# Next pair's token gather split across the two halves of the down projection

## The chip, the cores and the metric

One core of a Trainium2 chip runs the whole program. The metric is device time in microseconds (us), the median of a few runs of one kernel; lower is better. The engines are TensorE (PE in the profile; PEld is its weight load), VectorE (DVE), ScalarE (ACT), GpSimd (POOL) and SyncE (SP), and 16 DMA engines move data between HBM and on-chip memory.

## The reference

The kernel computes one decoder layer for 256 tokens of width 1024: two attention branches, then a mixture of experts, then a gated embedding and a norm. Only the mixture of experts is touched. Its core, cut down:

```
logits = xf @ w_router + b_router                  # 32 experts
top_val, top_idx = lax.top_k(logits, 4)            # 4 experts per token
gu  = xb @ w_gate_up[e] + b_gate_up[e]             # xb: the tokens of expert e; 1024 x 2048 weights
glu = minimum(gu[:, ::2], 7); lin = clip(gu[:, 1::2], -7, 7)
act = glu * sigmoid(1.702 * glu) * (lin + 1)
y   = act @ w_down[e] + b_down[e]                  # 1024 x 1024 weights
out = segment_sum(y * weight, token)
```

All of it is in float32, so an expert's weights are 12 MB and the 32 experts' 403 MB.

## The kernel before

The experts are taken in 16 pairs, numbered 0 to 15. Each expert of a pair has 64 token slots, so a pair fills 128 columns or rows. One pass of the loop over pairs `p` on TensorE does, in this order:

1. `gate_up_pair(p)`: the bias of each of four PSUM banks (`bias`, banks 4 to 7, L1553), then the gate-and-up product (L1613) with the gathered tokens `xg` as the stationary operand and the streamed weights moving. VectorE and ScalarE make `act` from it.
2. `scatter_pair(p - 1)` (L1584): the result of the pair before goes back to its tokens in banks 0 to 3.
3. `act_transposes(p, 0)` and `(p, 1)` (L1664) into banks 4 and 5, which ScalarE saves as `actT` (L693).
4. The down projection into banks 6 and 7: `down_wide` for pairs 5 to 11 (L1693), `down_pair` for the others (L1712), `down_last` for pair 15. It has two steps, `q` = 0 and 1, each over half of the contraction. Between them stands `comb_transpose` (L1572) into bank 5, whose copy to `combT` by VectorE (L1147) is counted in `ct_saved`. In step 1 bank 6 (`n` = 0) is finished before bank 7 (`n` = 1) is begun.
5. `gather` (L1545) for the next pair: 16 products of 128 x 128, eight into bank 4 and eight into bank 5, with columns of the activations `h` as stationary operand and the one-hot table `hot` moving. `save_gathered` on VectorE (L1175) then multiplies each bank by the norm's gain and writes half of `xg`. For pairs 5 to 12 the columns of `h` are taken at twice the stride (`by_wide_rows`), for the others by `by_rows`.

VectorE copies bank 6 and bank 7 to `Y` (L1150, counted in `y_saved`) before `save_gathered`, and the biases of the next pair go to banks 6, 7, 4, 5 in that order.

Weights come in units through a ring of ten buffers of 2 MB (`slot0` to `slot3` and `down_slot`), which all the DMA work of the expert part uses. SyncE alone issues them, strictly in order, in one loop; before each unit it waits until the unit that used the buffer before has been read. In pairs 5 to 12 two buffers are taken as one unit of 4096 KB for gate and up (four units a pair), and in pairs 5 to 11 also for down (two units a pair). The buffers of the last step of down become free with the second count of `dn_done`, by the last product into bank 7:

```
            elif step < dn_steps(p) - 1:
                eng.wait_ge(unit_used, ahead + gu_steps(p) + step)
            else:
                eng.wait_ge(dn_done, DN * (p + 1))
```

In a wide pair there is one step of loads for down, so both its units wait for that count. By the ring's order they are taken over by a gate-and-up unit and by the first down unit of the next pair but its gate-and-up work. The unit after these waits for the first half of the next pair's gate-and-up.

Of the kernel before, what the change touches and what calls it, by code (L numbers as in the profile page):

```python
# [42 lines left out]
FT = FF // P  # L43
# [11 lines left out]
PAIRS = E // 2  # L55
# [99 lines left out]
        RANK[_name] = _r + 1  # L155

PROJ_PAIR = 12
ADD_PAIR = 6
WIDE_FROM = 5
def wide(p, kind="gu"):  # L160
# [67 lines left out]
def build(nc, a, out):  # L228
    ctx = ExitStack()
    with ctx:  # L230
# [644 lines left out]
        def _(dve):  # L875
# [236 lines left out]
            def pair(p):  # L1112

                def clip_chunk(n):
                    dve.wait_ge(gu_done, GU * p + (n + 1))
                    if GU * p + n >= 2:
                        dve.wait_ge(sig_done, GU * p + n - 1)
                    clip(bank[4 + n], act_chunk(n), n % 2, clipped)

                def gate_chunk(n):  # L1120
                    dve.wait_ge(sig_done, GU * p + (n + 1))
                    v.tensor_tensor(act_chunk(n), act_chunk(n), ex[n % 2], ALU.mult).then_inc(act_made, 1)

                if p:
                    dve.wait_ge(ct_done, p)
                for half in range(2):
                    s = slice(SLOTS * half, SLOTS * (half + 1))
                    ins = one_hot([comb[:, t, s] for t in range(TT)], lambda t: col(posm, t, 2 * p + half),
                                  lambda t: col(wr, t, 2 * p + half))
                ins.then_inc(comb_made, 1)  # L1130
                if p + 1 < PAIRS:
                    dve.wait_ge(gather_done, 2 * p + 2)
                    pair_hot(p + 1)
                clip_chunk(0)
                clip_chunk(1)
                gate_chunk(0)
                clip_chunk(2)
                gate_chunk(1)
                clip_chunk(3)
                gate_chunk(2)  # L1140
                gate_chunk(3)
                if p + 1 < PAIRS:
                    pair_picker(p + 1)
                if p == 0:
                    save_gathered(1, (0, 1))
                dve.wait_ge(ct_done, p + 1)
                v.tensor_copy(combT, bank[5][:, 0:T]).then_inc(ct_saved, 1)  # L1147
                for n in range(DN):
                    dve.wait_ge(dn_done, DN * p + (n + 1))
                    v.tensor_copy(Y[:, CHUNK * n:CHUNK * (n + 1)], bank[6 + n][:, :]).then_inc(y_saved, 1)  # L1150
                if p == PROJ_PAIR:
                    for n in (2, 3):
                        dve.wait_ge(proj_done, n + 1)
                        v.tensor_copy(proj[:, 1, 512 * (n - 2):512 * (n - 1)], bank[4 + n][:, :]).then_inc(proj_dve, 1)
                if 0 < p < PAIRS - 1:
                    save_gathered(p + 1, (4, 5))

            def make_jobs():
# [9 lines left out]
                v.tensor_copy(jobs_i[:, :], jobf).then_inc(jobs_made, 1)  # L1168


            def save_gathered(p, banks):

                for n in range(2):
                    dve.wait_ge(gather_done, 2 * p + n + 1)
                    v.tensor_tensor(xg[:, 4 * n:4 * n + 4], bank[banks[n]][:, :].rearrange("p (k s) -> p k s", k=4),  # L1175
                                    gain_of(p)[:, 4 * n:4 * n + 4].unsqueeze(2).to_broadcast([P, 4, P]), ALU.mult).then_inc(xg_saved, 1)
# [118 lines left out]
        def _(pe):  # L1295
# [241 lines left out]
            pe.wait_ge(sel_made, 2)  # L1537
            mm(b[:, 0:E], tri[:, 0:P], sel[:, 1], start=False, stop=True).then_inc(unit_done, 1)

            def gather(done, banks, columns):  # L1540

                for n in range(2):
                    for i in range(4):
                        for t in range(TT):
                            last = mm(bank[banks[n]][:, i * P:(i + 1) * P], h[:, t, columns(4 * n + i)], hot[:, t],  # L1545
                                      start=(t == 0), stop=(t == TT - 1))
                    last.then_inc(done, 1)
# [53 lines left out]
            def gate_up_pair(p):  # L1601

                r, steps = rows_per(p), gu_steps(p)

                def rows_at(m, j, half):
                    if ("gu", p, m, half) == OUTSIDE:
                        return outside[j]
                    return slot_of("gu", p, m, half)[:, 2 * FF * j:2 * FF * (j + 1)]

                def piece(n, m, j):  # L1610
                    for half, c in enumerate(AB):
                        w = rows_at(m, j, half)
                        last = mm(bank[4 + n][c, :], xg[:, r * m + j, c], w[:, CHUNK * n:CHUNK * (n + 1)],  # L1613
                                  start=False, stop=(m == steps - 1 and j == r - 1), skip_group_check=True)
                    return last

                if p:
                    pe.wait_ge(ind_made, p + 1)
                if p == PROJ_PAIR + 1:
                    pe.wait_ge(proj_dve, 2)  # L1620
                if p == 0:
                    pe.wait_ge(xg_saved, 1)
                else:
                    for n in (0, 1, 2, 3) if p == 1 else (2, 3, 0, 1):
                        if n < 2:
                            pe.wait_ge(ct_saved, p)
                            pe.wait_ge(xg_saved, 2 * p + n + 1)
                        else:
                            pe.wait_ge(y_saved, DN * (p - 1) + n - 1)
                        bias(bank[4 + n], n, AB)  # L1630
                for m in range(steps):
                    fine = ld_fine["gu", m] if p == PAIRS - 1 and ("gu", m) in FINE else None
                    if not fine:
                        ring_landed(pe, "gu", p, m)
                    if p == 0 and m == GU_STEPS // 2:
                        pe.wait_ge(xg_saved, 2)
                    if m < steps - 1:
                        for j in range(r):
                            if fine:
                                pe.wait_ge(fine[j], 32)  # L1640
                            for n in range(GU):
                                last = piece(n, m, j)
                            if ("gu", p, m) in HALF and j == 0:
                                last.then_inc(half_used, 1)
                        last.then_inc(unit_used, 1)
                    if p == 0 and m == 1:
                        transpose_weights()
                for n in range(GU):
                    if fine and n == 2:
                        pe.wait_ge(ct_saved, p)  # L1650
                        scatter_to(0)
                        scatter_to(2)
                    if fine and n % 2 == 0:
                        pe.wait_ge(fine[n // 2], 32)
                    for j in range(r):
                        last = piece(n, steps - 1, j)
                    last.then_inc(gu_done, 1)
# [24 lines left out]
            def down_wide(p):  # L1682

                ring_landed(pe, "dn", p, 0)
                for q in range(2):
                    pe.wait_ge(at_saved, 2 * p + q + 1)
                    if q:
                        pe.wait_ge(comb_made, p + 1)
                        comb_transpose(bank[5], ct_done)
                    ks = range(4 * q, 4 * q + 4)  # L1690
                    for k, n in [(k, n) for n in range(DN) for k in ks] if q else [(k, n) for k in ks for n in range(DN)]:
                        for half, c in enumerate(AB):
                            last = mm(bank[6 + n][c, :], actT[:, k, c],  # L1693
                                      slot_of("dn", p, 0, half)[:, D * k + CHUNK * n:D * k + CHUNK * (n + 1)],
                                      start=(k == 0), stop=(k == FT - 1), skip_group_check=True)
                        if k == FT - 1:
                            last.then_inc(dn_done, 1)

            def down_pair(p):

                for q in range(DN_STEPS):
# [6 lines left out]
                            p_transposes()  # L1708
                    order = [(j, n) for n in range(DN) for j in range(4)] if q and p else [(j, n) for j in range(4) for n in range(DN)]
                    for j, n in order:  # L1710
                        for half, c in enumerate(AB):
                            last = mm(bank[6 + n][c, :], actT[:, 4 * q + j, c],  # L1712
                                      slot_of("dn", p, q, half)[:, D * j + CHUNK * n:D * j + CHUNK * (n + 1)],
# [4 lines left out]
                            last.then_inc(dn_done, 1)  # L1718
                    if not q:
                        last.then_inc(unit_used, 1)  # L1720

            def down_last(p):

# [70 lines left out]
            for p in range(PAIRS):  # L1794
# [22 lines left out]
                if p == PROJ_PAIR:  # L1817
# [5 lines left out]
                            pe.wait_ge(y_saved, DN * p + n - 1)  # L1823
                        projection(n)
                    pe.wait_ge(proj_act, 2)
                if 0 < p < PAIRS - 1:
                    pe.wait_ge(hot_made, p + 2)
                    pe.wait_ge(ct_saved, p + 1)
                    gather(gather_done, (4, 5), by_wide_rows if wide(p + 1) else by_rows)
# [85 lines left out]
```

## Time and profile before

| | |
|---|---|
| median of 3 runs | 1177.66 us (1177.57 to 1177.96) |
| profiled execution, its own time | 1177.69 us |
| its span, first to last instruction | 1175.7 us |
| PE busy / DVE busy / ACT busy | 97% / 24% / 10% |
| DMA rate, mean over the span | 377 GB/s |
| HBM read | 441.22 MB |

The span leaves out some 2.0 us of the time. Busy shares are averages over stages with different limits. In a timeline a number in brackets is the idle time of the engine before that row, and what ended it.

### The profile page before, as it was taken

How to read it: one execution, taken by the hardware profiler on the slowest of the kernel's cores; microseconds unless marked ns; L12 is line 12 of the kernel's file. 1: busy time of each engine (PE TensorE's matmuls, PEld its weight loads, DVE VectorE, ACT ScalarE, POOL GpSimd, SP SyncE). 2: the span in 40 equal slices, each digit the busy share in tenths (PEclk: the TensorE clock that was granted, in tenths of full speed). 3: DMA queues.
4: the chain of work that ended last, by engine and by line, in shares of the span. 5: the costliest groups of instructions: out<-in, count | busy, mean ns of one | idle time of the engine just before them, and what ended most of it. 6: DMA issues, size and time to landing. Idle time of an engine off the chain costs nothing.

```text
span 1175.7 us, 12321 instructions
## 1 busy us (share of the span) xinstructions
PE 1145.2 (97%) x5336; PEld 574.5 (49%) x5336; DVE 276.3 (24%) x735; ACT 112.4 (10%) x238; POOL 1.4 (0%) x8
## 2 busy tenths in 40 slices
PE   9999999999999999989999999999999999999997
PEld 8868886643343443534444344444444444434344
DVE  3124312334212131202121212121212111312124
ACT  1024410200000000000000000000000010000022
POOL 0000000000000000000000000000000000000000
PEclk9999999999999999989999999999999999999999
DMA  9833349599999999999999999999999999999980
GB/s 344 332 144 144 143 175 399 214 395 418 427 428 427 426 428 427 435 433 429 430 431 424 432 431 430 432 431 431 430 432 429 423 427 425 428 427 426 415 337 37
DMA packets 40664, 443.10 MB, mean 377 GB/s; under 512 B 5128, under 2 KB 9888, under 8 KB 19872
## 3 DMA queue, kind: packets, MB, share of 16 engines
q1 hardware_dynamic: 40272, 441.99, 89.7%
q8 instruction: 44, 0.72, 0.2%
q10 hardware_dynamic: 304, 0.28, 0.1%
q14 instruction: 12, 0.10, 0.0%
q0 software_dynamic: 32, 0.01, 0.0%
HBM read 441.22 MB, written 1.05 MB: 376 GB/s over the span
## 4 chain that ended last, share of the span: by engine, by line
PE 79%; DMA 19%; ACT 1%; issue 0%; DVE 0%; SPq 0%; POOL 0%; DVEq 0%; POOLq 0%
PE bank L1613 27%; DMA slot<-in_w_gate_up 12%; PE bank L1317 11%; PE bank L1693 8%; PE bank L1712 7%; PE bank L1545 5%; PE bank L1584 4%; DMA slot<-in_w_down 3%; PE bank L1460 2%; PE bank L1863 2%; DMA down_slot<-in_w_gate_up 2%; PE bank L1553 2%; DMA down_slot<-in_w_down 2%; PE bank L1727 1%; PE bank L1325 1%; ACT gates L693 1%
## 5 line engine op out<-in xcount | busy, mean ns | idle before, releaser
L1613 PE MATMUL bank<-slot,gates 128*64 128x512 f32 x1648 | 429.3, 598 | 10.9 <-DMA slot<-in_w_gate_up 9.7
L1613 PEld LDWEIGHTS bank<-slot,gates 128*64 128x64 f32 x1648 | 141.7, 138 | 245.4 <-issue 243.3
L1613 PE MATMUL bank<-down_slot,gates 128*64 128x512 f32 x384 | 148.3, 598 | 2.7 <-DMA slot<-in_w_gate_up 2.7
L1100 DVE TENSOR_SCALAR xnT<-bank 128x256 f32<-128x256 f32 x64 | 27.2, 425 | 348.7 <-PE bank L1613 348.3
L1693 PE MATMUL bank<-slot,gates 128*64 128x512 f32 x320 | 99.1, 595 | 2.8 <-ACT gates L693 1.0
L1712 PE MATMUL bank<-slot,gates 128*64 128x512 f32 x432 | 99.2, 595 | 2.1 <-ACT gates L693 2.1
L805 ACT ACTIVATE xnT<-xnT 128x256 f32<-128x256 f32 x64 | 26.7, 417 | 772.2 <-DVE xnT L1100 772.2
L1545 PEld LDWEIGHTS bank<-xnT,h 128*128 128x128 f32 x480 | 87.3, 267 | 11.8 <-issue 11.8
L1545 PE MATMUL bank<-xnT,h 128*128 128x128 f32 x480 | 90.0, 346 | 0.0
L1317 PE MATMUL bank<-xnT,slot 128*128 128x256 f32 x384 | 83.5, 379 | 0.0
L1317 PEld LDWEIGHTS bank<-xnT,slot 128*128 128x128 f32 x384 | 72.8, 190 | 10.3 <-issue 0.5
L1613 PEld LDWEIGHTS bank<-down_slot,gates 128*64 128x64 f32 x384 | 46.1, 138 | 62.7 <-issue 62.6
L1712 PEld LDWEIGHTS bank<-slot,gates 128*64 128x64 f32 x432 | 33.9, 137 | 57.5 <-issue 57.5
L1584 PE MATMUL bank<-branches,small 128*128 128x512 f32 x128 | 59.7, 605 | 0.0
L1693 PE MATMUL bank<-down_slot,gates 128*64 128x512 f32 x128 | 56.6, 595 | 1.2 <-DMA slot<-in_w_down 0.9
L1693 PEld LDWEIGHTS bank<-slot,gates 128*64 128x64 f32 x320 | 31.4, 137 | 42.4 <-issue 42.4
L1150 DVE COPY branches<-bank 128x512 f32<-128x512 f32 x32 | 22.1, 692 | 103.4 <-PE bank L1712 47.7
L1147 DVE COPY small<-bank 128x256 f32<-128x256 f32 x16 | 6.8, 425 | 159.4 <-PE bank L1572 159.4
L1584 PEld LDWEIGHTS bank<-branches,small 128*128 128x128 f32 x128 | 22.8, 190 | 35.1 <-issue 34.6
L1175 DVE TENSOR_TENSOR gates<-bank,small 128x512 f32<-128x512 f32 x32 | 22.1, 692 | 68.6 <-PE bank L1545 66.6
L693 ACT ACTIVATE gates<-bank 128x512 f32<-128x512 f32 (+2 forms) x49 | 27.0, 585 | 80.3 <-PE bank L1664 61.7
L1553 PE MATMUL bank<-b_gate_up,xnT 32*64 32x512 f32 x256 | 31.6, 611 | 0.0
(236 smaller groups left out, 760.4 us busy)
## 6 DMA issues: line engine op xcount, KB each, us to landing
slot<-in_w_gate_up SPq DMA_DIRECT2D x26, 4096.0 KB, 27.6
slot<-in_w_gate_up SPq DMA_DIRECT2D x42, 2048.0 KB, 23.6
slot<-in_w_down SPq DMA_DIRECT2D x25, 2048.0 KB, 26.3
slot<-in_w_down SPq DMA_DIRECT2D x10, 4096.0 KB, 24.3
down_slot<-in_w_gate_up SPq DMA_DIRECT2D x12, 2048.0 KB, 29.6
down_slot<-in_w_gate_up SPq DMA_DIRECT2D x6, 4096.0 KB, 26.9
slot<-in_w_gate_up SPq DMA_DIRECT2D x18, 1024.0 KB, 12.3
down_slot<-in_w_down SPq DMA_DIRECT2D x4, 4096.0 KB, 28.4
```

The costliest lines, as they stand in the source:

```text
L693: return nc.scalar.activation(o, i, ACT.Copy, scale=scale)
L805: nc.scalar.activation(ex[n % 2], glu[n % 2], ACT.Sigmoid, scale=ALPHA).then_inc(sig_done, 1)
L1100: v.tensor_scalar(glu[b], psum[:, 0:CHUNK:2], LIMIT, None, ALU.min).then_inc(clip_sem, 1)
L1317: last = mm(b[:, n * T:(n + 1) * T], w[:, k, c:c + P], src[:, k], start=(k == 0), stop=(k == tiles - 1))
L1460: last = mm(b[:, 0:c1 - c0], gates[:, k, tok(t)], W[3][:, k, c0:c1], start=(k == 0), stop=(k == KT - 1))
L1545: last = mm(bank[banks[n]][:, i * P:(i + 1) * P], h[:, t, columns(4 * n + i)], hot[:, t], start=(t == 0), stop=(t == TT - 1))
L1553: mm(b[c, :], ind[c32, c], bgu[c32, :], start=True, stop=False, skip_group_check=True)
L1584: return mm(bank[n][:, :], combT[:, tok(n // 2)], Y[:, 512 * (n % 2):512 * (n % 2 + 1)], start=first, stop=False, skip_group_check=True)
L1613: last = mm(bank[4 + n][c, :], xg[:, r * m + j, c], w[:, CHUNK * n:CHUNK * (n + 1)], start=False, stop=(m == steps - 1 and j == r - 1), sk ...
L1693: last = mm(bank[6 + n][c, :], actT[:, k, c], slot_of("dn", p, 0, half)[:, D * k + CHUNK * n:D * k + CHUNK * (n + 1)], start=(k == 0), sto ...
L1712: last = mm(bank[6 + n][c, :], actT[:, 4 * q + j, c], slot_of("dn", p, q, half)[:, D * j + CHUNK * n:D * j + CHUNK * (n + 1)], start=(q == ...
L1863: last = mm(gate_bank[n][:, 0:c1 - c0], hn3T[:, k, tok(t)], w_gate[k // 4][:, k % 4, c0:c1], start=(k == 0), stop=(k == KT - 1))
```

## The change

For pairs 1 to 11, 13 and 14 the gather for the next pair no longer stands behind the down projection. Its half for bank 4 stands between the two steps of down, ahead of `comb_transpose`, and its half for bank 5 stands in the second step, between the products into bank 6 and those into bank 7. Pair 12 (`PROJ_PAIR`) keeps its gather at the end. VectorE saves the bank-4 half ahead of the first copy to `Y` and the bank-5 half ahead of the second. The biases of the next pair go to banks 4, 5, 6, 7, except after pair 12.

```
+def gathers_within_down(p):
+    return 0 < p < PAIRS - 1 and p != PROJ_PAIR
...
                 for n in range(DN):
+                    if gathers_within_down(p):
+                        save_gathered(p + 1, (4, 5), (n,))
                     dve.wait_ge(dn_done, DN * p + (n + 1))
...
-                if 0 < p < PAIRS - 1:
+                if p == PROJ_PAIR:
                     save_gathered(p + 1, (4, 5))
...
-                    for n in (0, 1, 2, 3) if p == 1 else (2, 3, 0, 1):
+                    for n in (2, 3, 0, 1) if p == PROJ_PAIR + 1 else (0, 1, 2, 3):
...
                     for k, n in [(k, n) for n in range(DN) for k in ks] if q else [(k, n) for k in ks for n in range(DN)]:
+                        if (k, n) == (FT // 2, 1) and gathers_within_down(p):
+                            pe.wait_ge(ct_saved, p + 1)
+                            gather_part(p + 1, 1)
                         for half, c in enumerate(AB):
...
+                    if not q and gathers_within_down(p):
+                        pe.wait_ge(hot_made, p + 2)
+                        gather_part(p + 1, 0)
...
                     for j, n in order:
+                        if q and (j, n) == (0, 1) and gathers_within_down(p):
+                            pe.wait_ge(ct_saved, p + 1)
+                            gather_part(p + 1, 1)
...
                     if not q:
                         last.then_inc(unit_used, 1)
+                        if gathers_within_down(p):
+                            pe.wait_ge(hot_made, p + 2)
+                            gather_part(p + 1, 0)
...
-                if 0 < p < PAIRS - 1:
+                if p == PROJ_PAIR:
                     pe.wait_ge(hot_made, p + 2)
                     pe.wait_ge(ct_saved, p + 1)
                     gather(gather_done, (4, 5), by_wide_rows if wide(p + 1) else by_rows)
```

On TensorE, from the transposes of pair 7 to the gate-and-up of pair 8, there stood (`xnT` holds `hot`, `comb` and the bias picker, `gates` holds `xg` and `actT`; a pair's columns of 64 are its two experts):

```order
L1664 MATMUL bank<-cmain,branches 128x128 x8
L1693 MATMUL bank<-slot,gates 64x512 x16
L1572 MATMUL bank<-cmain,xnT 128x128 x2
L1693 MATMUL bank<-slot,gates 64x512 x16
L1545 MATMUL bank<-xnT,h 128x128 x16
L1553 MATMUL bank<-b_gate_up,xnT 64x512 x8
L1613 MATMUL bank<-slot,gates 64x512 x32
```

and with the change there stands, in the same place:

```order
L1673 MATMUL bank<-cmain,branches 128x128 x8
L1705 MATMUL bank<-slot,gates 64x512 x16
L1554 MATMUL bank<-xnT,h 128x128 x8
L1581 MATMUL bank<-cmain,xnT 128x128 x2
L1705 MATMUL bank<-slot,gates 64x512 x8
L1554 MATMUL bank<-xnT,h 128x128 x8
L1705 MATMUL bank<-slot,gates 64x512 x8
L1562 MATMUL bank<-b_gate_up,xnT 64x512 x8
L1622 MATMUL bank<-slot,gates 64x512 x32
```

No product is added or removed; all 16 of the gather now stand ahead of the last eight of the down projection. On VectorE, from the last step of one pair to the first tables of the next, there stood (with what each waits for):

```order
L1147 COPY small<-bank 128x256 [waits comb_transposed]
L1150 COPY branches<-bank 128x512 [waits down_done] x2
L1175 TENSOR_TENSOR gates<-bank,small 128x512 [waits gather_done] x2
L1081 TENSOR_SCALAR xnT<-cmain,xnT 128x64 [waits comb_transposed]
L1081 TENSOR_SCALAR xnT<-cmain,xnT 128x64 x3
```

and now there stands:

```order
L1151 COPY small<-bank 128x256 [waits comb_transposed]
L1181 TENSOR_TENSOR gates<-bank,small 128x512 [waits gather_done]
L1156 COPY branches<-bank 128x512 [waits down_done]
L1181 TENSOR_TENSOR gates<-bank,small 128x512 [waits gather_done]
L1156 COPY branches<-bank 128x512 [waits down_done]
L1085 TENSOR_SCALAR xnT<-cmain,xnT 128x64 [waits comb_transposed]
L1085 TENSOR_SCALAR xnT<-cmain,xnT 128x64 x3
```

The last operation that the next pair's biases wait for was the save of the gather's second half; it is now the copy of bank 7.

## Rows read from the trace of the kernel before

**Rows 1.** The page: its first line, and the chain that ended last.
```profile
span 1175.7 us, 12321 instructions
...
PE 79%; DMA 19%; ACT 1%; issue 0%; DVE 0%; SPq 0%; POOL 0%; DVEq 0%; POOLq 0%
```

**Rows 2.** Busy time by stretch: us, engines, PE clock, DMA share, GB/s.
```profile
240.00:500.00 260.00, 255.82 (x1250) 105.09 (x1246) 69.84 (x211) 13.77 (x30) 0.00 (x0) 1.00 1.01 426
500.00:540.00 40.00, 34.91 (x135) 12.86 (x136) 6.47 (x17) 1.67 (x4) 0.00 (x0) 0.87 1.00 431
540.00:755.00 215.00, 213.48 (x985) 96.22 (x985) 39.32 (x103) 9.35 (x20) 0.00 (x0) 1.00 1.00 430
755.00:1120.00 365.00, 354.25 (x1650) 150.57 (x1646) 75.91 (x195) 20.58 (x44) 0.00 (x0) 1.00 1.00 427
1140.00:1160.00 20.00, 20.00 (x54) 9.33 (x53) 9.29 (x30) 6.26 (x16) 0.00 (x0) 1.00 0.06 27
```

**Rows 3.** Waits of TensorE: us in total, times, longest us.
```profile
PE bank L1613 <- DMA slot<-in_w_gate_up: 12.4, 8, 3.8
...
PE bank L1693 <- DMA slot<-in_w_down: 1.8, 2, 0.9
```

**Rows 4.** SyncE's issues by time, pairs 6 to 8: start, us, count.
```profile
580.48 14.49 SPq L563 DMA_DIRECT2D slot<-in_w_gate_up  x3
619.20 0.33 SPq L563 DMA_DIRECT2D down_slot<-in_w_gate_up  x1
619.57 23.45 SPq L563 DMA_DIRECT2D slot<-in_w_down  x2
...
656.80 0.43 SPq L563 DMA_DIRECT2D down_slot<-in_w_gate_up  x1
675.75 0.33 SPq L563 DMA_DIRECT2D slot<-in_w_gate_up  x1
...
713.35 19.28 SPq L563 DMA_DIRECT2D slot<-in_w_gate_up  x2
```

**Rows 5.** Single issues to landing, windows at 594.6, 619.1, 619.5 and 642.6 us.
```profile
slot<-in_w_gate_up SPq DMA_DIRECT2D x1, 4096.0 KB, 34.1
...
down_slot<-in_w_gate_up SPq DMA_DIRECT2D x1, 4096.0 KB, 19.2
...
slot<-in_w_down SPq DMA_DIRECT2D x1, 4096.0 KB, 28.5
...
slot<-in_w_down SPq DMA_DIRECT2D x1, 4096.0 KB, 15.1
```

**Rows 6.** The boundary of pairs 6 and 7, by time: start, us, operation.
```profile
618.13 0.59 PE L1693 MATMUL bank<-down_slot,gates 128*64 128x512 f32 x1
...
618.56 0.59 PE L1693 MATMUL bank<-down_slot,gates 128*64 128x512 f32 x1
...
619.09 7.73 PE L1545 MATMUL bank<-xnT,h 128*128 128x128 f32 x32
...
619.21 0.69 DVE L1150 COPY branches<-bank 128x512 f32<-128x512 f32 x1 [2.74 <-PE bank L1693]
...
626.75 2.02 PE L1553 MATMUL bank<-b_gate_up,xnT 32*64 32x512 f32 x16
```

**Rows 7.** Issue to landing with nothing ahead, windows at 223.5 and 92.8 us.
```profile
slot<-in_w_down SPq DMA_DIRECT2D x1, 2048.0 KB, 7.8
...
slot<-in_w_branch SPq DMA_DIRECT2D x1, 4096.0 KB, 14.0
```

**Rows 8.** Issue to landing, windows at 656.7 and 713.3 us.
```profile
down_slot<-in_w_gate_up SPq DMA_DIRECT2D x1, 4096.0 KB, 30.1
...
slot<-in_w_gate_up SPq DMA_DIRECT2D x1, 4096.0 KB, 32.2
```

**Rows 9.** A narrow boundary, pairs 14 and 15.
```profile
1080.55 4.04 PE L1545 MATMUL bank<-xnT,h 128*128 128x128 f32 x32
```

**Rows 10.** The last pair: TensorE's last gate-and-up wait, SyncE's issues for it.
```profile
1107.79 3.65 PE L1613 MATMUL bank<-slot,gates 128*64 128x512 f32 x16 [0.50 <-DMA slot<-in_w_gate_up]
...
1060.81 34.05 SPq L589 DMA_DIRECT2D slot<-in_w_gate_up  x8
```

More of the change, by code:

```diff
@@ L1168, in make_jobs, with save_gathered @@
                 v.tensor_copy(jobs_i[:, :], jobf).then_inc(jobs_made, 1)
-            def save_gathered(p, banks):
-                for n in range(2):
+            def save_gathered(p, banks, parts=range(2)):
+                for n in parts:
                     dve.wait_ge(gather_done, 2 * p + n + 1)
@@ L1538, in _, with gather_part, gather @@
             mm(b[:, 0:E], tri[:, 0:P], sel[:, 1], start=False, stop=True).then_inc(unit_done, 1)
-            def gather(done, banks, columns):
-                for n in range(2):
+            def gather_part(p, n):
+                gather(gather_done, (4, 5), by_wide_rows if wide(p) else by_rows, (n,))
+            def gather(done, banks, columns, parts=range(2)):
+                for n in parts:
                     for i in range(4):
```

## The prediction

> **What bounds the kernel now.** I read four views, in this order. The page first: its chain that ended last is TensorE for 79% and a DMA for 19% [rows 1], which looks like a kernel bound by TensorE. The busy times by stretch contradict that. From 240 to 1120 us the 16 DMA engines are busy for all of the time at 426 to 431 GB/s; only behind the last weights are they idle [rows 2]. So the chain names TensorE for long stretches because a buffer's release starts each transfer, but the transfer then queues. The waits of TensorE come third: in the two largest groups it waits 14.2 us in ten places for gate-and-up and down weights, at most 3.8 us at a time [rows 3]. TensorE is a little faster than the stream and is stopped whenever it catches up. The last such stop for gate and up is 0.50 us long, at 1107.79 us [rows 10]; behind it nothing that the change touches remains. The end is thus set by when the last weights land, and that is set by the stream, as long as SyncE keeps it fed.
>
> Whether it is fed is the fourth view, the single issues. A 4096 KB unit issued at about 594.5 us (the last of three that SyncE's row covers up to 594.97 us) lands 34.1 us later, at 628.6 [rows 4, 5]. The units issued at 619.20 and 619.57 land at 638.4 and 648.1, and the one at 642.70 (the second of the row that ends at 643.02) at 657.8 [rows 4, 5]. The landings are 9.7 to 9.8 us apart however long each unit queued: the slowest of the 16 DMA engines never pauses, and its pace, 9.7 us a unit, is the pace of the kernel. What matters in the change is how much of this queue is left when SyncE issues the next unit.
>
> **The change part by part.** *TensorE's work.* The gather is 16 products in 32 records, 7.66 us from 619.09 to 626.75 at a wide boundary and 4.0 us at a narrow one [rows 6, 9]. It is moved whole, so its work stays. Eight boundaries have the wide gather (pairs 4 to 11), five the narrow one. Down's records start in pairs 0.43 us apart; the step from down to the gather takes 0.53, a cost of 0.10 us for a change of shape [rows 6]. Between down and gather or transpose there were two such steps a pair and there still are two, since the bank-4 half now leans on the transpose; one step back into down is added, and a step from down to the biases takes the place of one from the gather. I put both together at 0.1 us a pair, between nothing and twice the 0.10, so 1.3 us over 13 pairs (bounds 0 and 2.6). TensorE stops for the stream 14.2 us, so this is absorbed, at 0 us on the path. Only in pairs 5 to 8, where it does not stop, could 0.2 us arrive at pair 6's issue.
>
> *The waits.* Before, the last biases needed the save of the bank-5 half, 0.69 us of VectorE as its neighbours of that size; TensorE had no idle time there, so nothing is there to gain. Now bank 7's bias needs the copy of bank 7. That copy starts 0.12 us behind the next TensorE instruction and takes 0.69 [rows 6]. In front of the bias stand those of banks 4, 5 and 6; all four take 2.02 us, so three are 1.5 us of cover for 0.8 us. Cost nothing; without the cover it would be 0.8 us a pair. The bank-5 half needs the copy of the combine table, which has the products into bank 6 as cover, eight pairs of records, 3.4 us. The bank-4 save comes between that copy and down's first count, idle time of VectorE, which is busy 24% of the span. The bank-4 half needs the one-hot table, made some tens of us earlier.
>
> *What is late next: the release of down's buffers.* The second count of down comes when the last product into bank 7 is done. With all 16 gather products ahead of it, it comes 7.7 us later in a wide boundary, 4.0 in a narrow one, while the next pair's gate-and-up starts when it did. SyncE waits there, at 619.20 us for pair 6, with two units of 4096 KB behind the wait, and the next one is not issued before 642.70 [rows 4], so SyncE's order delays no others. At 619.20 the queue still holds work until 628.6, which is 9.4 us. The delayed issue comes at 626.9. How long a fresh unit needs beyond its 9.7 us when nothing is ahead has two rows: 7.8 us for 2048 KB of down weights, whose share of the pace is 4.9, leaves 2.9; 14.0 us for 4096 KB of another matrix leaves 4.3 [rows 7]. I take 2.9, as the same weights into the same ring. Then the unit lands at 626.9 + 9.7 + 2.9 = 639.5 in place of 638.4: **a loss of 1.1 us of stream** in pair 6. By 4.3 the loss is 2.5 us; if only part of the start-up counts, because other DMA engines of the 16 still work, it is nothing. The Trainium skill, "DMA: Bandwidth & Descriptors", section "Anatomy of one DMA", gives a transfer a fixed cost of about 2.0 us beside its bytes, mostly the receipt at its end; by that the loss would be 0.3 us and the time 1178.0. The trace's 2.9 is larger, and the sum goes by it.
>
> *The same for the other pairs.* Pair 7: the unit issued at 656.80 lands at 686.9, and down's wait ends at 675.75, so 11.2 us are left against 7.7 + 2.9 = 10.6 [rows 4, 8]. Pair 8: 713.35 + 32.2 = 745.6 against an issue at 732.3 (SyncE's row from 713.35 ends at 732.63), so 13.3 us are left [rows 4, 8]. Each us lost in pair 6 adds to what is left in the later ones. The narrow pairs lose only 4.0 us. Pair 14's release moves from 1080.5 to 1084.5 [rows 9], and SyncE is busy until 1094.86 issuing gate-and-up weights [rows 10], so down's come no later. So one place pays, once.
>
> **The sum.** The profiled execution took 1177.69 us against a median of 1177.66, so no correction. 1177.7 + 0 (TensorE) + 0 (waits) + 1.1 (stream, pair 6) = 1178.8 us, 0.09% more. What a measurement of this kernel can tell from no change is about 0.2%, 2.4 us.
>
> **The rivals.**
> *Nothing is lost.* The queue bridges the delay because the start of a new unit overlaps the end of the one before in each DMA engine. For it: the landings stay 9.7 us apart at 642.70, where 5.4 us were left. Against it: here only 1.7 us are left at the new issue. Time 1177.7, within 0.2% too.
> *The queue runs dry for longer (other side).* Place: pair 6's down. Price: each us that its release comes later than 625.7, or that start-up costs above 2.9, is a us of the end. It decides from 2.4 us on, that is with start-up at 4.2, near the 4.3 of the second row: 1180.2 to 1180.3. The same happens if TensorE reaches pair 6 later. From 500 to 540 us its granted clock is 0.87, a mix of 2.4 and 1.2 GHz, after it stood idle for weights [rows 2, 3]: 0.13 of 40 us is 5.2 us of its work. TensorE does not stop again before 755, so another dip of that size would go straight into the issue of pair 6: up to 1184. The kernel before has 6.5 us of spare there (9.4 less 2.9) and does not feel it; the new one has none.
> *The gather's place pays.* If TensorE bound the kernel and the saves stopped it, hiding 0.69 us at 13 boundaries would be worth 9.0 us: 1168.7. The clock's dip could vanish too. Against it: TensorE has no idle time at that place to give back (the biases start as the gather ends [rows 6]), and a faster TensorE only stops longer for weights. So its chance is small and its price is not taken into the range.
>
> **How the numbers follow.** Forecast of a small loss, 0.5 to 2.3 us: 0.45. Nothing lost: 0.30. Dry for longer: 0.18. Faster: 0.07. So faster 0.07, same 0.75, slower 0.18. The likeliest own range is 1178.2 to 1180.0. The range for 8 in 10 reaches below to 1176.6, for the spread between builds about no loss, and above to 1181.2, to take in the 4.3 us start-up with a part of TensorE's added steps.
>
> **What would show it.** In the profile after: TensorE's waits for weights still 13 to 17 us in total; the gather's time unchanged; pair 6's release near 627 us and the landing behind it more than 9.7 us, by about 1, after the one before; all later landings and the stop near 1108 us later by the same amount; no idle time of TensorE ahead of the biases. The prediction is wrong if landings spread at several pairs, if TensorE waits for a copy, or if the waits for weights shrink while the time falls.

## The result and the profile after

The changed kernel takes 1179.82 us (median of 17 runs, 1179.22 to 1181.24) against 1177.53 us (1177.15 to 1177.96): 2.3 us more, ratio 1.0019 with a 95% interval of 1.0012 to 1.0025. It is slower, by an amount just under the 2.4 us that the prediction called telling. The profiled execution took 1181.24 us, the longest of the 17, so its late landings are read against its own course and not as the median's loss. Its first page line and the chain that ended last:

```profile
span 1179.3 us, 12295 instructions
...
PE 79%; DMA 19%; ACT 1%; issue 0%; DVE 0%; SPq 0%; DVEq 0%
```

The chain has the same shares as before [rows 1], although the time has grown: shares of a chain do not show a loss of this size. The busy times by stretch (columns as in [rows 2]) show where:

```profile
240.00:500.00 260.00, 256.35 (x1252) 104.79 (x1248) 69.43 (x211) 13.76 (x30) 0.00 (x0) 1.00 1.01 426
500.00:540.00 40.00, 34.74 (x133) 11.99 (x133) 6.03 (x16) 1.67 (x4) 0.00 (x0) 0.83 1.00 430
540.00:755.00 215.00, 213.26 (x981) 95.14 (x981) 39.38 (x105) 9.34 (x20) 0.00 (x0) 1.00 0.99 424
755.00:1120.00 365.00, 353.32 (x1646) 149.62 (x1644) 72.42 (x188) 19.55 (x42) 0.00 (x0) 1.00 1.00 427
```

Only the stretch from 540 to 755 us lost more than 1 GB/s, 430 to 424. That is 1.4% of 215 us, 3.0 us of stream. Inside it, around the end of pair 6's down projection, three short stretches of the kernel after:

```profile
600.00:627.00 27.00, 26.66 (x114) 15.09 (x114) 2.40 (x4) 1.09 (x2) 0.00 (x0) 1.00 0.95 410
627.00:630.00 3.00, 3.00 (x22) 0.61 (x20) 2.17 (x8) 0.00 (x0) 0.00 (x0) 1.00 0.63 175
630.00:645.00 15.00, 15.00 (x72) 5.03 (x70) 0.31 (x2) 0.00 (x0) 0.00 (x0) 1.00 0.97 418
```

and of the kernel before:

```profile
600.00:627.00 27.00, 26.67 (x121) 15.06 (x125) 2.64 (x5) 1.09 (x2) 0.00 (x0) 1.00 1.00 430
627.00:630.00 3.00, 3.00 (x22) 0.71 (x12) 2.33 (x9) 0.00 (x0) 0.00 (x0) 1.00 1.04 448
```

From 627 to 630 us the DMA share is 0.63 and the rate 175 GB/s, where they were 1.04 and 448. TensorE is busy nearly throughout in both. Microsecond by microsecond, after:

```profile
626.00:627.00 1.00, 1.00 (x8) 0.33 (x6) 0.00 (x0) 0.00 (x0) 0.00 (x0) 1.00 0.38 164
627.00:628.00 1.00, 1.00 (x10) 0.22 (x12) 0.17 (x1) 0.00 (x0) 0.00 (x0) 1.00 0.00 0
628.00:629.00 1.00, 1.00 (x14) 0.19 (x4) 1.00 (x4) 0.00 (x0) 0.00 (x0) 1.00 1.32 360
```

These views count a packet where it starts. Between 627 and 628 us no packet of weights starts at all. The same moment by time (start, us, operation), after:

```profile
620.20 4.00 PE L1554 MATMUL bank<-xnT,h 128*128 128x128 f32 x16
...
627.72 1.94 PE L1562 MATMUL bank<-b_gate_up,xnT 32*64 32x512 f32 x16
627.83 0.33 SPq L567 DMA_DIRECT2D down_slot<-in_w_gate_up  x1
627.83 0.69 DVE L1156 COPY branches<-bank 128x512 f32<-128x512 f32 x1 [2.90 <-PE bank L1705]
```

The biases start 0.11 us before the copy of bank 7 and are not interrupted. What answers to SyncE's issue at 619.20 [rows 4] now stands at 627.83. SyncE's issues around it, after:

```profile
581.59 14.16 SPq L567 DMA_DIRECT2D slot<-in_w_gate_up  x3
...
628.20 15.71 SPq L567 DMA_DIRECT2D slot<-in_w_down  x2
...
657.68 0.43 SPq L567 DMA_DIRECT2D down_slot<-in_w_gate_up  x1
684.50 0.33 SPq L567 DMA_DIRECT2D slot<-in_w_gate_up  x1
```

and single issues to their landing, read at 595.4, 627.8, 628.3, 643.6, 657.8 and 684.5 us:

```profile
slot<-in_w_gate_up SPq DMA_DIRECT2D x1, 4096.0 KB, 33.2
...
down_slot<-in_w_gate_up SPq DMA_DIRECT2D x1, 4096.0 KB, 13.5
...
slot<-in_w_down SPq DMA_DIRECT2D x1, 4096.0 KB, 22.9
...
slot<-in_w_down SPq DMA_DIRECT2D x1, 4096.0 KB, 17.2
...
down_slot<-in_w_gate_up SPq DMA_DIRECT2D x1, 4096.0 KB, 32.2
...
slot<-in_w_gate_up SPq DMA_DIRECT2D x1, 4096.0 KB, 15.1
```

The last issue of the row from 581.59 is at 595.32 and lands at 628.5. The next one, at 627.83, lands at 641.3: 12.8 us later and not 9.7. This is 2.9 us behind the landing at 638.4 of before [rows 5]. The two after it land at 651.1 and 660.8, again 9.7 apart, 3.0 behind. Pair 7 pays nothing: its release at 684.50 stands 5.4 us ahead of the landing of the unit issued at 657.68 (689.9), and its own unit lands at 699.6, 9.7 later. TensorE's last stop for gate and up, 0.50 us at 1107.79 before [rows 10], and its waits in total (us, times, longest) after:

```profile
1111.48 3.65 PE L1622 MATMUL bank<-slot,gates 128*64 128x512 f32 x16 [1.58 <-DMA slot<-in_w_gate_up]
```

```profile
PE bank L1622 <- DMA slot<-in_w_gate_up: 14.7, 9, 3.9
...
PE bank L1705 <- DMA slot<-in_w_down: 1.8, 2, 0.9
```

The stop is 3.7 us later, of which 3.0 had arisen by pair 6. The distance of the two traces is not constant in between, because in both of them single units land late although the queue is full. The unit that the kernel before issued at 732.30 lands at 756.2, 10.6 us after the one ahead of it (713.35 and 32.2 us, [rows 8]); the one that the kernel after issued at 830.7 lands at 866.4, 11.4 us after the one ahead (issued at 830.3, 24.7 us). Their times to landing, read at 732.2 and 830.7 us:

```profile
slot<-in_w_gate_up SPq DMA_DIRECT2D x1, 4096.0 KB, 23.9
...
slot<-in_w_gate_up SPq DMA_DIRECT2D x1, 4096.0 KB, 35.8
```

What delays these is open. They make a difference of about 1 us between two single profiles a weak sign. The two groups of waits grow from 14.2 us [rows 3] to 16.5. TensorE waits longer for weights that come later.

### The profile page after: what moved, and what is told of

Same layout as the page of the kernel before. It is cut to its first block, busy times and chain, and to the rows that moved or that the text cites. A ratio compares the mean times of both kernels' runs of the same rounds, so it can differ in the third digit from the quotient of the medians.

```text
span 1179.3 us, 12295 instructions
## 1 busy us (share of the span) xinstructions
PE 1146.6 (97%) x5336; PEld 571.7 (48%) x5336; DVE 274.9 (23%) x735; ACT 112.3 (10%) x238; POOL 1.4 (0%) x8
## 4 chain that ended last, share of the span: by engine, by line
PE 79%; DMA 19%; ACT 1%; issue 0%; DVE 0%; SPq 0%; DVEq 0%
PE bank L1622 27%; DMA slot<-in_w_gate_up 12%; PE bank L1323 11%; PE bank L1705 8%; PE bank L1730 7%; PE bank L1554 6%; PE bank L1593 4%; DMA slot<-in_w_down 4%; PE bank L1466 2%; PE bank L1884 2%; PE bank L1562 2%; DMA down_slot<-in_w_down 2%; DMA down_slot<-in_w_gate_up 1%; PE bank L1748 1%; PE bank L1331 1%; ACT gates L697 1%
## 5 line engine op out<-in xcount | busy, mean ns | idle before, releaser
L1554 PE MATMUL bank<-xnT,h 128*128 128x128 f32 x480 | 93.5, 349 | 0.0
## 6 DMA issues: line engine op xcount, KB each, us to landing
slot<-in_w_gate_up SPq DMA_DIRECT2D x18, 1024.0 KB, 12.5
```

## The experiments

In each, the time is set against the kernel before, measured beside it on the same chip. "Left" below is the time from an issue to the landing of the unit ahead of it. Three theories stand: A, the stream runs dry once, at pair 6; B, TensorE's added changes of shape reach the end; C, every late release costs a little.

**Pair 6 alone.**
```
-    return 0 < p < PAIRS - 1 and p != PROJ_PAIR
+    return 0 < p < PAIRS - 1 and p == 6
```
(the gather, saves and order of biases stay as before at the other boundaries)

> The gather for pair 7 alone is moved into pair 6's down projection; at the other twelve boundaries everything stands as in the kernel before. Theory A (the stream runs dry once, behind pair 6's late release): the whole loss stays, 2 to 3 us over the kernel before, ratio about 1.002, and the landing behind pair 6's release comes 12.5 to 13 us after the one before it instead of 9.7. Theory B (TensorE's added changes of shape, 0.12 us at each of 13 boundaries, reach the end): 0.1 us, ratio 1.0001. Theory C (many small losses of the stream, one at each late release): about a thirteenth to a fifth of the loss, under 0.5 us.

Measured 1179.74 us against 1177.88, ratio 1.0016 (1.0007 to 1.0025). That is 1.9 us more, just under the 2 to 3 of theory A: one boundary of thirteen holds nearly the whole loss. B and C, with at most 0.5 us, lie outside the interval and fall as its main cause. The issue of pair 6's release, and single issues to landing at 594.8 and 627.3 us, in this kernel:

```profile
627.24 0.33 SPq L567 DMA_DIRECT2D down_slot<-in_w_gate_up  x1
```

```profile
slot<-in_w_gate_up SPq DMA_DIRECT2D x1, 4096.0 KB, 34.2
...
down_slot<-in_w_gate_up SPq DMA_DIRECT2D x1, 4096.0 KB, 13.8
```

The unit ahead was issued at 594.7 and landed at 628.9, so 1.7 us were left; the next lands at 641.0, 12.1 later. The expectation had asked for 12.5 to 13.

**All but pair 6.**
```
+    return 0 < p < PAIRS - 1 and p not in (6, PROJ_PAIR)
```

> The change at all boundaries but that of pair 6, whose gather stays behind down. Theory A: the time of the kernel before, within 0.6 us, ratio 1.0000 to 1.0005, all landings 9.7 us apart. Theory B: twelve thirteenths of the added steps, 1.5 us, if they reach the end, ratio 1.0013 to 1.0018. Theory C: most of the loss stays, ratio about 1.0017.

Measured 1178.88 us (1177.39 to 1180.08) against 1177.88, ratio 1.0008 (0.9999 to 1.0017): more than A allowed, and short of B. The interval holds no change, so by the time alone it decides nothing. The landings suggest a reason. SyncE's issues in pair 7 of this kernel:

```profile
657.31 0.44 SPq L567 DMA_DIRECT2D down_slot<-in_w_gate_up  x1
684.12 0.33 SPq L567 DMA_DIRECT2D slot<-in_w_gate_up  x1
```

and their times to landing, read at 657.4 and 684.2 us:

```profile
down_slot<-in_w_gate_up SPq DMA_DIRECT2D x1, 4096.0 KB, 30.1
...
slot<-in_w_gate_up SPq DMA_DIRECT2D x1, 4096.0 KB, 13.7
```

657.31 + 30.1 = 687.4, so 3.3 us are left at 684.12, and the unit lands at 697.8, 10.4 after the one ahead. Pair 7 loses 0.7 us once pair 6 does not lose first, so the landings were not all 9.7 apart, as A had expected. That these 0.7 us are the 1.0 of the median is not shown. In this profile TensorE's last stop for gate and up comes 0.5 us later than before, and the landing behind pair 6's release was 0.5 us later already (638.8 against 638.4):

```profile
1108.30 3.65 PE L1622 MATMUL bank<-slot,gates 128*64 128x512 f32 x16 [0.90 <-DMA slot<-in_w_gate_up]
```

**Half of the gather at all boundaries.** The bank-4 half stays between the steps of down; the bank-5 half and its save go back behind it.
```
-                        if (k, n) == (FT // 2, 1) and gathers_within_down(p):
-                            pe.wait_ge(ct_saved, p + 1)
-                            gather_part(p + 1, 1)
...
+                if gathers_within_down(p):
+                    pe.wait_ge(ct_saved, p + 1)
+                    gather_part(p + 1, 1)
```

> At all 13 boundaries only the bank-4 half of the gather is moved between the steps of down; the bank-5 half stays behind down, with its save behind the last copy and the biases in the order of before. The release comes 3.9 us later instead of 7.7. Theory A: pair 6's issue at about 623.5 us leaves 5 us of queue, more than a start-up of 3.8 us, so nothing is lost: ratio 1.0000 to 1.0005. Theory B: nearly as many changes of shape as in the full change, so 1 us or more, ratio 1.001. Theory C: half of the loss, ratio 1.001.

Measured 1178.14 us against 1177.88, ratio 1.0002 (0.9993 to 1.0011). The release of pair 6 and its time to landing:

```profile
623.66 0.33 SPq L567 DMA_DIRECT2D down_slot<-in_w_gate_up  x1
```

```profile
down_slot<-in_w_gate_up SPq DMA_DIRECT2D x1, 4096.0 KB, 15.3
```

It lands at 639.0; the unit ahead of it (issued at 595.2, 34.0 us) at 629.2. With 5.6 us left the landings are 9.7 or 9.8 apart, as before. The time alone does not separate no loss from the 1 us of theories B and C, since the interval reaches to 1.0011; the landing does.

**The whole change, with pair 6's extra work in pair 4.**
```
-ADD_PAIR = 6
+ADD_PAIR = 4
```

> The changed kernel, with the 5.9 us of TensorE work that adds down's biases and the residual rows to banks 0 to 3 done in pair 4 instead of pair 6. Nothing else moves. Theory A: TensorE reaches pair 6's release about 6 us earlier (about 622 us) and the queue still holds 6 us or more, while in pair 4 the added work is absorbed by the 7 us that TensorE stands waiting for weights at 480 to 520 us: the loss is gone, ratio 1.0000 to 1.0005. Theory B: TensorE does the same work, ratio 1.0019 as the changed kernel. Theory C: one release of thirteen is mended, the loss stays above 1.5 us.

Measured 1177.87 us against 1177.88, ratio 0.9999 (0.9990 to 1.0008). The loss is gone with all 13 gathers moved. Pair 6's release in this kernel:

```profile
622.39 0.33 SPq L567 DMA_DIRECT2D down_slot<-in_w_gate_up  x1
```

It comes 5.4 us earlier than in the changed kernel, with 6.7 left (the unit ahead was issued at 595.0 and took 34.1 us). B and C, with 1.0019 and over 1.5 us, lie outside the interval. The bias rows' work was what made pair 6 the tight one.

**Pair 6 alone, with three quarters of the gather ahead.** Four of the bank-5 products go behind down.
```
-                            gather_part(p + 1, 1)
+                            gather_columns(p + 1, range(0, 2))
...
+                if gathers_within_down(p):
+                    gather_columns(p + 1, range(2, 4)).then_inc(gather_done, 1)
```

> Only pair 6, with the bank-4 half and four of the eight bank-5 products ahead of the last products of down, the other four behind them. The release comes 5.8 us later (about 625.2 us) and some 3.4 us of queue are left. Theory A with a start-up of 3.8 to 4.1 us, as the two runs with a dry queue showed it: a loss of 0.4 to 0.7 us, ratio 1.0003 to 1.0006, and a landing 10.1 to 10.4 us after the one before. With a start-up of 2.9 us, as predicted: no loss at all. Theory B: 0.1 us.

Measured 1177.99 us against 1177.64, ratio 1.0002 (0.9993 to 1.0011). The time cannot tell 0.35 us from none. Its release, and single issues to landing at 594.5 and 625.1 us:

```profile
625.03 0.33 SPq L567 DMA_DIRECT2D down_slot<-in_w_gate_up  x1
```

```profile
slot<-in_w_gate_up SPq DMA_DIRECT2D x1, 4096.0 KB, 34.1
...
down_slot<-in_w_gate_up SPq DMA_DIRECT2D x1, 4096.0 KB, 13.9
```

594.4 + 34.1 = 628.5 leaves 3.4 us; the unit lands at 638.9, 10.5 after it, where 10.1 to 10.4 were expected. The start-up (issue to landing, less 9.7) is 4.2 here and not 2.9.

**Pair 6 alone, later still.** The bank-5 half is computed twice.
```
                             pe.wait_ge(ct_saved, p + 1)
+                            gather_once_more(p + 1)
                             gather_part(p + 1, 1)
```

> Only pair 6, with the whole gather ahead of the last products, and its bank-5 half computed twice there (the second overwrites the first with the same values), so that the release comes 3.9 us later again, 11.6 us in all. Theory A: the queue is dry 2.3 us before the issue, the loss is 3.9 + 2.3 = 6.2 us, ratio 1.0053, one us for each us of delay beyond the first run's. Theory B (TensorE's time itself): 3.9 us more than the kernel before plus 0.1, ratio 1.0034.

Measured 1184.05 us (5 runs) against 1177.64, ratio 1.0052 (1.0038 to 1.0065): 6.4 us, where A had 6.2 and B 4.0. The interval, about 4.5 to 7.7 us, leaves B out. From the first run to this one TensorE's work grows by 3.9 us and the loss by 4.5; in the profiles the release comes 4.6 us later (631.88 against 627.24). Its release, and the times to landing at 595.7 and 631.9 us:

```profile
631.88 0.33 SPq L567 DMA_DIRECT2D down_slot<-in_w_gate_up  x1
```

```profile
slot<-in_w_gate_up SPq DMA_DIRECT2D x1, 4096.0 KB, 34.7
...
down_slot<-in_w_gate_up SPq DMA_DIRECT2D x1, 4096.0 KB, 13.7
```

The unit ahead landed at 630.3, 1.6 us before the issue; the next landing is 15.2 us behind it, a loss of 5.5 at this place in this execution.

**All but pairs 6 and 7.**
```
+    return 0 < p < PAIRS - 1 and p not in (6, 7, PROJ_PAIR)
```

> As the second run, with pair 7's gather left behind down as well. Theory A: the 1.0 us of the second run came from pair 7's release, which had 3.3 us of queue left; without it ratio 1.0000 to 1.0004. Theory B: 11 of 13 boundaries keep their added changes of shape, ratio 1.0008 as the second run.

Measured 1177.74 us (1177.29 to 1178.61) against 1177.64, ratio 1.0000 (0.9991 to 1.0009). Eleven boundaries moved cost nothing that can be measured. This fits pair 7 as the source of the 1.0 us of the run with twelve, but the intervals of the two runs overlap, so it does not prove it.

**The kernel before, with less work for TensorE.**
```
-                if p == ADD_PAIR:
-                    add_bias_of_down()
-                    add_rows()
```

This kernel leaves out down's biases and the residual rows, so its result is not the layer's. In the kernel before the two take TensorE 5.9 us, from 594.07 to about 600:

```profile
594.07 2.33 PE L1777 MATMUL bank<-small,gates 32*128 32x256 f32 x16
596.33 3.70 PE L1784 MATMUL bank<-h,cmain 128*128 128x512 f32 x8
```

> The kernel before with 5.9 us of TensorE's work left out in pair 6: down's biases and the residual rows are not added to the result. The stream of weights is the same. If the stream sets the end: ratio 0.9998 to 1.0003. If TensorE set it, 5.9 us less: ratio 0.995.

Measured 1177.72 us against 1177.64, ratio 1.0001 (0.9992 to 1.0010). TensorE's waits in this kernel:

```profile
PE bank L1613 <- DMA slot<-in_w_gate_up: 15.3, 8, 3.8
PE bank L1693 <- DMA slot<-in_w_down: 5.1, 5, 1.4
```

They add up to 20.4 us against 14.2 [rows 3]: 6.2 us more waiting for 5.9 us less work. This shows that the stream and not TensorE's work sets the end.

Together, for the issue of pair 6's release. The first three columns are read from one profiled execution each, the last from the medians:

| kernel | left, us | to landing, us | behind the unit ahead, us | against before, us |
|---|---|---|---|---|
| before | 9.4 | 19.2 | 9.7 | 0 |
| changed, bias rows in pair 4 | 6.7 | 16.4 | 9.7 | 0.0 |
| half ahead, all pairs | 5.6 | 15.3 | 9.7 | +0.3 |
| three quarters, pair 6 | 3.4 | 13.9 | 10.5 | +0.35 |
| whole, pair 6 | 1.7 | 13.8 | 12.1 | +1.9 |
| the change | 0.7 | 13.5 | 12.8 | +2.3 |
| half again, pair 6 | -1.6 | 13.7 | 15.2 | +6.4 |

The time to landing falls with what is left until it meets a floor of 13.5 to 13.9 us, which is 9.7 us of bytes and 3.8 to 4.2 us of start-up. With 5.6 us left or more nothing is lost, with 3.4 us 0.8 us are; from there on each us of delay costs about one.

## Why the prediction was right or wrong

*The bound* was right. The stream sets the end; 5.9 us less of TensorE's work changed the time by 0.1 us. That the slowest DMA engine "never pauses" was too strong: some landings are 10.6 us apart in the same trace, with a full queue.

*TensorE's added steps* were put at 0.1 us a pair and absorbed. Down's first product of pair 6 starts at 605.45 us and that of pair 7 at 662.12 in the chain of the kernel after, 56.67 us, against 56.55 before (604.68 to 661.23): 0.12 us. The run without pairs 6 and 7 shows them absorbed. *The waits* cost nothing, as said: the biases run on while bank 7 is copied. TensorE's waits for weights are 16.5 us in total, inside the 13 to 17 that were named as a sign. Another sign did not come as written: the later landings are not all later by the same amount.

*What is late next* was named rightly, with its place: the release at pair 6, predicted at 626.9 us and seen at 627.83. The 0.9 us have two parts. TensorE began pair 6's down 0.8 us later than before (605.45 against 604.68) in this execution; the added step is 0.1. The 0.8 us were there ahead of pair 6. Later weights or a lower granted clock near 520 us can have made them, and no run separates the two.

*The size* is where the sum was wrong. The term "a loss of 1.1 us of stream" was mis-sized, at half of the 2.3 us that were measured: 2.9 us of start-up were taken from a 2048 KB load of down weights, because they were the same weights into the same ring. The dry issues of 4096 KB took 13.5 to 13.9 us, 3.8 to 4.2 above the pace, beside the other row's 4.3, which was of the same size and stood in the prediction as the far end. With 4.0 and the release as predicted the term is 7.7 + 4.0 - 9.4 = 2.3 us, and the sum 1180.0, next to the measured 1179.8. So close an agreement is partly luck: the start-up is now fitted to these runs, and in the one profile of the changed kernel the place cost 3.1 us (12.8 less 9.7). The 1.7 us that were to be left at the issue came out as 1.7 in the run with pair 6 alone and as 0.7 in the change. The Trainium skill, "DMA: Bandwidth & Descriptors", section "Anatomy of one DMA", fits a fixed cost of about 2.0 us to transfers that GpSimd issues. The prediction applied it to SyncE's loads, which gave 0.3 us. The five dry or nearly dry issues here, at 3.8 to 4.2, do not agree with it for a 4096 KB load of SyncE, and the measurement decides.

*The other pairs.* "Each us lost in pair 6 adds to what is left in the later ones" held: pair 7 had 5.4 us left in the change and lost nothing, and 3.3 us left without pair 6's loss and landed 0.7 late. That pair 7 would pay by itself was not predicted, since 11.2 against 10.6 left it 0.6 us; with 4.0 of start-up it is short by 0.5. The same mis-sized term is behind both.

*The rivals.* That nothing is lost fell, since the interval of the time leaves out 1. The rival of a longer dry queue had the mechanism's price right: it put the turning point at 4.2 us of start-up for 2.4 us, and start-up was 4.0. What the likeliest case and this rival called two cases is one, and the measured loss of 2.3 us lies on the border between them. That it fell just inside the likeliest case is luck, since the start-up behind that case was 1.1 us too short.

Open: why the profiled execution ends 1.4 us above the median, and why single units land late behind a full queue. The 17 runs of the changed kernel spread over 2.0 us. The 17 of the kernel before spread over 0.8 us, but the 27 of it beside the later experiments over 1.9 (1177.09 to 1178.94), so a wider spread of the changed kernel is not shown. The granted clock from 500 to 540 us, a mix of 2.4 and 1.2 GHz, is 0.83 after, 0.87 before and 0.91 in the profile with pair 6 alone, whose down projection of pair 6 starts at 605.45, 604.68 and 604.87 us. The lowest clock has the latest start, but the highest has not the earliest. No run separates the clock from other causes.

## What to carry to other kernels

When a stream of loads is the bound, price a reordering by what it does to the releases of buffers: take the landing of the unit ahead, subtract the time of the issue, and compare it with the start-up, here 4 us. Work moved ahead of the last reader of a buffer is a delay of the next load even if the computing engine's time stays the same. Take a start-up from a load of the same size, and look for other work in the tight place: here moving 5.9 us of it two pairs earlier removed the whole loss.

## What the runs showed of the hardware

A load of 4096 KB issued onto a queue with less than 3.5 us left lands 13.5 to 13.9 us after its issue in five cases (13.5, 13.7, 13.7, 13.8, 13.9), no matter whether 3.4 us were left or the unit ahead had landed 1.6 us before. With 5.6 to 9.4 us left at pair 6's release, its landing follows the one ahead by the pace of 9.7 us. The least that was left without a loss is 4.8 us: in the kernel after, two units issued at 538.65 and 565.47 us (times to landing below) land at 570.2 and 579.9.

```profile
slot<-in_w_gate_up SPq DMA_DIRECT2D x1, 4096.0 KB, 31.6
...
slot<-in_w_gate_up SPq DMA_DIRECT2D x1, 4096.0 KB, 14.5
```

One part of the start-up can be seen: after the issue at 627.83 no packet of weights starts until about 628.8, 1.0 us later. This line has the window from 628.5 to 629.5 us in 40 slices, with the first packets in the twelfth:

```profile
DMA  0000000000099999900990909000000900000000
```

The rival of no loss rested on the DMA engines that finish early taking up the new unit. They do so. In the run with three quarters ahead (issue at 625.03, the unit ahead landed at 628.5) the packets that start fall off and are back before that landing:

```profile
624.00:625.00 1.00, 1.00 (x7) 0.19 (x3) 0.00 (x0) 0.00 (x0) 0.00 (x0) 1.00 0.46 197
...
626.00:627.00 1.00, 1.00 (x8) 0.88 (x7) 0.00 (x0) 0.00 (x0) 0.00 (x0) 1.00 1.32 426
```

But the landing, which the last of them gives, does not come sooner. Why the last one needs 13.5 us or more is open.
